# Gate copied out of PSUM by ScalarE, opening loads in another order, and the second mixer's projection units and sample items placed anew

## The diff under test

Three things are altered. First, a gate unit's bank is copied to SBUF (`uo`) by ScalarE, its exponential is taken from that copy, and the bank is then given on; VectorE multiplies the numerators with the copy. For A the sum of numerators is written in place into `accO`. For B ScalarE's copy of `ps_o` goes away, and VectorE multiplies directly from `ps_o`. Second, the opening loads are issued in another order, with waits on units of the lead (x tiles 2 and 3) and on one rope unit later than before (tiles 4 to 7). Third, in B the units of the next tile come as RBQ, BV, BQ, BK, BQ, BQ, BKT instead of RBQ, BK, BV, BKT, BQ, BQ, BQ, the first output units one step later, and the sample's B items take 20 steps instead of 16.

```diff
@@ _plan
-            for at, u in ((0, ("RBQ", 0, T + 1, 0)), (0, ("BK", 0, T + 1, 0)), (1, ("BV", 0, T + 1, 0)), (2, ("BKT", 0, T + 1, 0)),
-                          (2, ("BQ", 0, T + 1, 0)), (3, ("BQ", 1, T + 1, 0)), (4, ("BQ", 2, T + 1, 0))):
+            for at, u in ((0, ("RBQ", 0, T + 1, 0)), (0, ("BV", 0, T + 1, 0)), (1, ("BQ", 0, T + 1, 0)), (2, ("BK", 0, T + 1, 0)),
+                          (2, ("BQ", 1, T + 1, 0)), (3, ("BQ", 2, T + 1, 0)), (4, ("BKT", 0, T + 1, 0))):
...
-            for n, at in enumerate((2, 3, 4, 4, 5, 6, 6, 7)):
+            for n, at in enumerate((3, 4, 4, 5, 5, 6, 6, 7)):
                 fill.setdefault(base + at, []).append(("O", 0, T - 1, n))
...
-        unit(b0 + 3 + x, "SHB", x, 0, 0)
-    piece(b0 + 2, "constB")
-    piece(b0 + 8, "rope", "B")
...
-    item = [b0 + 10 + n for n in range(16)]
+        unit(b0 + (0, 1, 2, 4)[x], "SHB", x, 0, 0)
+    piece(b0 + 1, "constB")
+    piece(b0 + 6, "rope", "B")
...
+    item = [b0 + 8 + n * 5 // 4 for n in range(16)]
@@ banks of the units
-        free = [b for b in (turn, 1 - turn) if hold[b] < i]
-        b = free[0]
-        ubank[u], before[u] = b, busy[b]
-        busy[b], turn = u, 1 - b
-        if u[0] in ("G", "BG"):
-            hold[b] = i
+        ubank[u], before[u] = turn, busy[turn]
+        busy[turn], turn = u, 1 - turn
@@ pe_bank
-            if w[0] in ("G", "BG"):
-                e.wait_ge(m_f.sem, m_f.at[(gated(w), "u")])
@@ pe_pv (before the numerators of the next set)
+        elif prev and prev["kind"] == "B":
+            e.wait_ge(m_f.sem, m_f.at[(k, "u")])
@@ act_unit, gate
+            uo = UO[fnum[k] % 2]
+            if fnum[k] >= 2:
+                e.wait_ge(m_mix.sem, fnum[k] - 1)
+            e.copy(out=uo[:, :], in_=bank[:, :]).then_inc(m_ea.sem, 1)
             if fnum[k]:
                 e.wait_ge(m_f.sem, m_f.at[(SETS[fnum[k] - 1], "m")])
-            e.activation(out=eG[:, :], in_=bank[:, :], func=AF.Exp, scale=-1.0).then_inc(m_ea.sem, 1)
+            e.wait_ge(m_ea.sem, m_ea.at[u])
+            e.activation(out=eG[:, :], in_=uo[:, :], func=AF.Exp, scale=-1.0).then_inc(m_ea.sem, 1)
@@ act_main, end of a B set
-                e.copy(out=UO[f % 2][:, :], in_=bankO[:, :]).then_inc(m_ao.sem, 1)
                 e.activation(out=MD[f % 2][:, :], in_=bankD[:, :], func=AF.Identity, bias=esink[:, st["j"]:st["j"] + 1]).then_inc(m_ao.sem, 1)
@@ dve_final, A
-            e.tensor_tensor(out=uo[:, :], in0=bankO[:, :], in1=accO[:, a], op=ALU.add).then_inc(m_f.sem, 1)
+            e.tensor_tensor(out=accO[:, a], in0=bankO[:, :], in1=accO[:, a], op=ALU.add).then_inc(m_f.sem, 1)
             e.tensor_tensor(out=md[:, :], in0=bankD[:, :], in1=accD[:, a], op=ALU.add).then_inc(m_f.sem, 1)
+            e.tensor_tensor(out=uo[:, :], in0=accO[:, a], in1=uo[:, :], op=ALU.mult).then_inc(m_f.sem, 1)
@@ dve_final, B
-        e.tensor_tensor(out=uo[:, :], in0=bankU[ubank[g]][:, :], in1=uo[:, :], op=ALU.mult).then_inc(m_f.sem, 1)
+            e.tensor_tensor(out=uo[:, :], in0=bankO[:, :], in1=uo[:, :], op=ALU.mult).then_inc(m_f.sem, 1)
@@ pool_main
-        e.dma_start(out=xsT, in_=d_xsT.rearrange("p (k n) -> p k n", k=8)).then_inc(m_xs.sem, 16)
         e.dma_start(out=wR, in_=d_wR.rearrange("p (k f) -> p k f", k=8)).then_inc(m_wR.sem, 16)
         for t in range(8):
-            if t >= 4:
-                e.wait_ge(m_un.sem, m_un.at[("RQ", 0, t - 3, 0)])
+            if t == 2:
+                e.wait_ge(m_un.sem, m_un.at[("V", 0, 0, 0)])
+            elif t == 3:
+                e.wait_ge(m_un.sem, m_un.at[("Q", 0, 1, 0)])
+            elif t >= 4:
+                e.wait_ge(m_un.sem, m_un.at[("RQ", 0, t - 2, 0)])
...
-            if t == 2:
+            if t == 1:
+                e.dma_start(out=xsT, in_=d_xsT.rearrange("p (k n) -> p k n", k=8)).then_inc(m_xs.sem, 16)
@@ sp_main
-        for t in range(2):
-            e.dma_start(out=cs[t][:, :], in_=dc["CS"][:, t * 512:(t + 1) * 512]).then_inc(m_cs[t].sem, 16)
+        e.dma_start(out=cs[0][:, :], in_=dc["CS"][:, 0:512]).then_inc(m_cs[0].sem, 16)
         for n in range(2):
             e.dma_start(out=ktab[n].rearrange("p x r f -> p (x r f)"), in_=dc["ktab"][KU[n][2]]).then_inc(m_kt[n].sem, 16)
+        e.wait_ge(m_xT[0].sem, 16)
+        e.dma_start(out=cs[1][:, :], in_=dc["CS"][:, 512:1024]).then_inc(m_cs[1].sem, 16)
```

More of the change, by code:

```diff
@@ L225, in _plan @@
     for x in range(4):
-        unit(b0 + 3 + x, "SHB", x, 0, 0)
-    piece(b0 + 2, "constB")
-    piece(b0 + 8, "rope", "B")
-    piece(b0 + 9, "pn", "B")
-    piece(b0 + 10, "new", "B")
-    unit(b0 + 11, "SNB", 0, 0, 0)
-    item = [b0 + 10 + n for n in range(16)]
+        unit(b0 + (0, 1, 2, 4)[x], "SHB", x, 0, 0)
+    piece(b0 + 1, "constB")
+    piece(b0 + 6, "rope", "B")
+    piece(b0 + 7, "pn", "B")
+    piece(b0 + 8, "new", "B")
+    unit(b0 + 9, "SNB", 0, 0, 0)
+    item = [b0 + 8 + n * 5 // 4 for n in range(16)]
     for g in range(4):
@@ L506, in build @@
         last_step[("B", st["T"]) if st["kind"] == "B" else ("A", st["j"])] = st["i"]
-    ubank, before, hold, busy = {}, {}, [-2, -2], [None, None]
+    ubank, before, busy = {}, {}, [None, None]
     turn = 0
     for i, u in [(-1, u) for u in LEAD] + [(i, u) for i in range(NV) for u in units(i)]:
-        free = [b for b in (turn, 1 - turn) if hold[b] < i]
-        b = free[0]
-        ubank[u], before[u] = b, busy[b]
-        busy[b], turn = u, 1 - b
-        if u[0] in ("G", "BG"):
-            hold[b] = i
+        ubank[u], before[u] = turn, busy[turn]
+        busy[turn], turn = u, 1 - turn
         m_un.add(u)
@@ L540, in count_unit @@
             m_ea.add(u)
+        if kind in ("G", "BG"):
+            m_ea.add((u, "e"))
         if kind == "Q" and j == 0 and T < 4:
@@ L649, in build @@
             else:
-                m_ao.add(k)
                 m_ao.add((k, "d"))
@@ L718, in pe_bank @@
         if w:
-            if w[0] in ("G", "BG"):
-                e.wait_ge(m_f.sem, m_f.at[(gated(w), "u")])
-            elif w[0] in ("K", "BK"):
+            if w[0] in ("K", "BK"):
                 e.wait_ge(m_ea.sem, m_ea.at[w])
@@ L1096, in act_main @@
                 if st["r"] == 0:
-                    e.wait_ge(m_f.sem, m_f.at[(before_d16(st), "uo")])
-                    e.wait_ge(m_f.sem, m_f.at[(before_d16(st), "ud")])
+                    e.wait_ge(m_f.sem, m_f.at[(before_d16(st), "u")])
                 e.wait_ge(m_pv.sem, m_pv.at[i])
@@ L1368, in dve_final @@
             e.wait_ge(m_mix.sem, f - 1)
-        if st["kind"] != "B":
-            e.wait_ge(m_pv.sem, m_pv.at[i])
+        e.wait_ge(m_pv.sem, m_pv.at[i])
         if st["kind"] == "A":
@@ L1374, in dve_final @@
                 e.wait_ge(m_ao.sem, m_ao.at[(("d16", st["j"], 3, st["H"]), "d")])
-            e.tensor_tensor(out=uo[:, :], in0=bankO[:, :], in1=accO[:, a], op=ALU.add).then_inc(m_f.sem, 1)
+            e.tensor_tensor(out=accO[:, a], in0=bankO[:, :], in1=accO[:, a], op=ALU.add).then_inc(m_f.sem, 1)
             e.tensor_tensor(out=md[:, :], in0=bankD[:, :], in1=accD[:, a], op=ALU.add).then_inc(m_f.sem, 1)
-            g = ("G", st["j"], st["T"], 0)
+            e.wait_ge(m_ea.sem, m_ea.at[(("G", st["j"], st["T"], 0), "e")])
             e.wait_ge(m_f.sem, at[(k, "uo")])
+            e.tensor_tensor(out=uo[:, :], in0=accO[:, a], in1=uo[:, :], op=ALU.mult).then_inc(m_f.sem, 1)
+            e.wait_ge(m_f.sem, at[(k, "ud")])
         elif st["kind"] == "F16":
@@ L1382, in dve_final @@
                 e.wait_ge(m_ao.sem, m_ao.at[(("acc", 0, 3, 0), "d")])
[L1383 to L1387, removed]
+            accOr, accDr = [acc.rearrange("p (t r x) -> p r t x", t=4, r=4)[:, r] for acc in (accO, accD)]
+            for o, bank, acc in ((accOr.rearrange("p t (m q) -> p t m q", q=4), bankO, accOr),
+                                 (md[:, :].rearrange("p (t m q) -> p t m q", t=4, q=4), bankD, accDr)):
+                e.tensor_tensor(out=o, in0=bank[:, :].rearrange("p (q t m) -> p t m q", q=4, t=4),
+                                in1=acc.rearrange("p t (m q) -> p t m q", q=4), op=ALU.add).then_inc(m_f.sem, 1)
+            e.wait_ge(m_ea.sem, m_ea.at[(("G", 0, r, 1), "e")])
             e.wait_ge(m_f.sem, at[(k, "uo")])
-        else:
-            g = ("BG", st["j"], st["T"], 0)
-            e.wait_ge(m_ao.sem, m_ao.at[k])
-        e.wait_ge(m_ea.sem, m_ea.at[g])
-        e.tensor_tensor(out=uo[:, :], in0=bankU[ubank[g]][:, :], in1=uo[:, :], op=ALU.mult).then_inc(m_f.sem, 1)
-        if st["kind"] == "B":
+            uo3 = uo[:, :].rearrange("p (t x) -> p t x", t=4)
+            e.tensor_tensor(out=uo3, in0=accOr, in1=uo3, op=ALU.mult).then_inc(m_f.sem, 1)
+            e.wait_ge(m_f.sem, at[(k, "ud")])
+        else:
+            e.wait_ge(m_ea.sem, m_ea.at[(("BG", st["j"], st["T"], 0), "e")])
+            e.tensor_tensor(out=uo[:, :], in0=bankO[:, :], in1=uo[:, :], op=ALU.mult).then_inc(m_f.sem, 1)
             e.wait_ge(m_ao.sem, m_ao.at[(k, "d")])
-        else:
```

(3 more changed lines are left out.)

## The program it belongs to

```python
h = x @ w_in                                  # 1024 -> qa ka va ga (512 each), qb (512), kb vb (128 each), gb (512)
qa, ka, qb, kb = rope(...)                    # first 16 of the 64 dims of each head
# mixer A: 8 heads; band of 128 keys at dilations 1, 4, 16, the three merged by their denominators
oa = sum_d num_d / sum_d den_d
# mixer B: 8 query heads, 2 kv heads, band of 128, a learned sink added to the denominator
ob = num / (den + exp(sink))
mix = concat(oa * silu(ga), ob * silu(gb))    # silu(g) = g / (1 + exp(-g))
y = layer_norm(alpha * x + mix @ w_o)
```

## The kernel as it stood

| | before |
|---|---|
| median of 3 runs | 1083.06 us (1082.3 to 1088.04) |
| profiled execution's own time | 1091.87 us |
| its span, slowest core (core 2) | 1090.2 us, mean granted clock 0.888 |
| the other cores | 1059.3 us at 0.906 (core 1) to 1081.3 us at 0.897 (core 4) |
| PE busy | 852.4 us (78%) |
| DVE busy | 652.2 us (60%) |
| ACT busy | 569.6 us (52%) |
| PE share of the chain that ended last | 47% |

### One profiled run, no edit

One profiled execution on the slowest core, in us unless ns is written; L12 is line 12 of the kernel. 1 busy time (PEld: TensorE's weight loads), 2 busy tenths in 40 slices (PEclk: granted clock), 3 DMA queues, 4 the chain that ended last, 5 costly groups with the idle time before them and its releaser, 6 DMA issues.

```text
span 1090.2 us, 24781 instructions; the slowest of 8 cores (1059.3 to 1090.2 us)
## 1 busy us (share of the span) xinstructions
PE 852.4 (78%) x8788; PEld 493.5 (45%) x8788; DVE 652.2 (60%) x1314; ACT 569.6 (52%) x902; POOL 50.8 (5%) x78
## 2 busy tenths in 40 slices
PE   2487779858788797688787976898897976879765
PEld 1354546536456456464464543444443534344322
DVE  1145465755766666667464563466746767676786
ACT  0144257535556464575666555466655444546562
POOL 2000000210001010010000000000000000000000
PEclk9889989869889799898797799999998888879898
DMA  9967541766684976673440317124322555432333
GB/s 146 169 136 144 113 95 43 113 100 124 142 112 79 140 104 150 114 110 91 98 123 10 75 29 188 46 75 127 101 97 78 154 139 127 106 80 103 119 113 141
DMA packets 132211, 118.64 MB, mean 109 GB/s; under 512 B 60556, under 2 KB 113564, under 8 KB 130172
## 3 DMA queue, kind: packets, MB, share of 16 engines
q1 hardware_dynamic: 101468, 92.19, 31.7%
q0 software_dynamic: 30624, 24.88, 18.0%
HBM read 107.35 MB, written 33.64 MB: 129 GB/s over the span
## 4 chain that ended last, share of the span: by engine, by line
PE 47%; DVE 15%; DMA 14%; issue 11%; ACT 9%; SPq 3%; DVEq 1%; ACTq 0%; POOL 0%; POOLq 0%
PE ps_u L843 18%; PE ps_u L855 8%; PE ps_u L850 7%; PE ps_o L915 5%; PE scores L879 4%; PE ps_d L931 3%; ACT arena L1043 3%; DMA arena<-arena 2%; DVE arena L1358 2%; DMA pkva<-arena 2%; DMA t_q<-arena 2%; DMA arena<-wA 2%; DMA arena<-ca 2%; DMA t_v<-arena 2%; DVE arena L1398 1%
## 5 line engine op out<-in xcount | busy, mean ns | idle before, releaser
L843 PE MATMUL ps_u<-xT_sb,arena 128*128 128x512 bf16 x1024 | 275.3, 418 | 57.3 <-DMA xT_sb<-xT 16.6
L1043 ACT ACTIVATE arena<-scores 128x1024 bf16<-128x1024 f32 (+1 forms) x236 | 239.5, 1018 | 92.1 <-PE scores L879 91.3
L1358 DVE TENSOR_TENSOR arena<-arena 128x1024 bf16<-128x1024 bf16 (+1 forms) x236 | 161.0, 683 | 174.3 <-ACT arena L1043 172.2
L855 PE MATMUL ps_u<-arena,xT_sb 128*128 128x128 bf16 x2560 | 173.0, 231 | 47.8 <-DVE arena L1184 29.9
L855 PEld LDWEIGHTS ps_u<-arena,xT_sb 128*128 128x128 bf16 x2560 | 160.9, 104 | 61.2 <-issue 57.7
L843 PEld LDWEIGHTS ps_u<-xT_sb,arena 128*128 128x128 bf16 x1024 | 99.8, 105 | 188.8 <-issue 109.8
L915 PE MATMUL ps_o<-arena 128*64 128x128 bf16 (+1 forms) x1616 | 104.4, 247 | 49.1 <-DVE arena L1358 28.2
L850 PE MATMUL ps_u<-arena 128*128 128x512 bf16 x512 | 124.1, 394 | 22.3 <-DVE arena L1418 10.5
L879 PE MATMUL scores<-arena 64*128 64x128 bf16 (+1 forms) x1616 | 112.6, 258 | 18.3 <-DMA arena<-arena 10.3
L1036 ACT ACTIVATE arena<-ps_u 128x512 f32<-128x512 f32 x64 | 38.3, 598 | 152.7 <-PE ps_u L843 152.4
L915 PEld LDWEIGHTS ps_o<-arena 128*64 128x64 bf16 x1616 | 57.9, 115 | 118.0 <-issue 112.7
(11 more groups left out here) (147 smaller groups left out, 745.1 us busy)
## 6 DMA issues: line engine op xcount, KB each, us to landing
arena<-ca SPq DMA_DIRECT2D x48, 256.0 KB, 7.2
arena<-x SPq DMA_DIRECT2D x21, 512.0 KB, 5.4
y<-arena SPq DMA_DIRECT2D x21, 512.0 KB, 3.0
xT_sb<-xT POOLq DMA_DIRECT2D x8, 1024.0 KB, 16.5
pkva<-arena SPq DMA_DIRECT2D x32, 256.0 KB, 3.9
arena<-t_v SPq DMA_DIRECT2D x15, 512.0 KB, 5.6
arena<-ca POOLq DMA_DIRECT2D x48, 128.0 KB, 8.3
xT_sb<-x SPq DMA_DIRECT2D x11, 512.0 KB, 4.8
```

Of the source, the lines that this page charges most:

```text
L843: mm = e.matmul(bank[:, :], lhsT=w[:, kc, c:c + 128], rhs=rhs, start=(kc == 0), stop=(kc == 7))
L855: mm = e.matmul(bank[:, r * 128:(r + 1) * 128], lhsT=xT[:, T, kc, r * 128:(r + 1) * 128], rhs=w[:, kc, c:c + 128], start=(kc == 0), stop=( ...
L1043: e.activation(out=pT[i % 2][:, :, lo:], in_=scores[i % 2][:, :, lo:], func=AF.Exp, scale=0.125).then_inc(m_ex.sem, 1)
L1358: e.tensor_tensor(out=p, in0=p, in1=m, op=ALU.mult).then_inc(m_mk.sem, 1)
```

## Expected

The prediction took TensorE, busy 852 of 1090 us, as the bound. Opening -8 + 2, B's order -10, B's gate -5 and mixer A -2 gave -23 us, about -20 after clock loss: 1063 us, range 1046 to 1079 us.

## Measured

Change in run time: +0.7%.

| | before | after |
|---|---|---|
| median | 1082.2 us (20 runs) | 1088.83 us (20 runs) |
| ratio after to before | | 1.007, 95% interval 1.0051 to 1.0088 |
| spans of the eight cores, profiled execution | 1059.3 to 1090.2 us | 1067.3 to 1089.0 us |

A forecast was written before the change was run, and what follows sets the result against it.

The forecast's parts named there:

- V, put ahead of K, was to save 10 us of its 19.1 us wait: Mixer B: V, needing no rope chain, goes second and K two units later; 10 us saved, the rest returning as other waits.
- B's waits only change their names: Mixer B, in the counter-case of about 1099 us: the new order saves nothing; chance 0.08 for slower by over 0.5%.
- 8 us less for the first scores: Opening: with x tiles 2 and 3 held back, small rope-row copies land earlier, taking 8 us of a 10.3 us wait.
- 2 us given back: Opening: x tile 7 comes one rope unit later, which may give back 2 us.
- The gate copy in B was put at -5 us: Mixer B: VectorE's 54.4 us wait for ScalarE's numerators copy goes away, and TensorE's 6.2 us bank wait shrinks; 5 us saved.
- The gate copy in mixer A was put at -2 us: Mixer A: 18.6 us more ScalarE copying, but two unit banks no longer block behind a gate; net -2 us.
- the fear that this would delay the score exponentials in full: Mixer A, counter-case: the extra copy precedes score exponentials at 32 sets, adding 18.6 us; chance 0.08 for slower by over 0.5%.
- The clock: Whole kernel: a denser TensorE may be granted a lower clock, losing a few us, so -20 us instead of -23 us.

## Review

### Why the prediction was wrong

The forecast was 1063 us, within 1046 to 1079 us, faster by about 20 us. The kernel took 1088.8 us against 1082.2 us before, a ratio of 1.007 (1.0051 to 1.0088). **The main cause is the new order of the projection units in mixer B.** Left as the only part of B's new placement, it makes the kernel 1090.6 us (1.0068 of the time before, 1.0032 to 1.0103); with the old placement in B and the rest of the change kept the kernel takes 1076.6 us (0.9935 of the time before, 0.9903 to 0.9968). B itself, from its first to its last score exponential in the mean of the eight cores, then takes 411.3 us and 397.7 us. It is not the only cause: with the old order alone put back, and the later output units and the spread sample items kept, the kernel takes 1083.9 us (1.0009, 0.9969 to 1.0049), so those two cost about 0.7% by themselves, 4.5 us of it behind the last exponential.

- **The step that failed: V, put ahead of K, was to save 10 us of its 19.1 us wait.** The reasoning was that V needs no rope chain. But the wait was for a bank, not for V's data. Two banks go round in turn, so whichever unit comes third waits for VectorE to finish the five operations on the rope rows in the first bank. In one tile this wait was 3.11 us for V with the old order and 3.11 us for Q with the new; in all of B 22.5 us and 21.6 us on one core, 22.1 us and 20.6 us in the mean of eight. The prediction's own counter-case ("B's waits only change their names") held, and more than that.
- **What it left out: K's bank became a second wait.** VectorE's products for K's rope had stood right behind those of the rope rows, so one wait paid for both. Moved two steps later they stand behind whatever VectorE is doing: in one tile two layer-norm products of 1.28 us and a mask of 0.68 us. There K's matmuls and ScalarE's copy of K were done 2.4 us before VectorE reached K's products. The output unit that comes next on that bank waited 2.20 us there, and output units waited 10.2 us for it in all of B; TensorE's idle time in B rose by 10.6 us. In the changed kernel itself, where the output units stand later, Q and sample units wait for K's bank instead, 6.3 us on one core. The page of the Trainium skill "PSUM — Partial Sum Buffer", section "Engine vs sequencer instructions", says that VectorE's queue is strictly first in, first out. By that rule K's products can't pass the layer-norm products ahead of them, and the trace agrees, with the 2.4 us in which K was ready and they stood behind longer instructions.
- **The tail was not in the sum at all.** Behind the last score exponential the changed kernel needs 48.1 us instead of 42.1 us. With only the sample's items, projections and output unit back at their old steps it needs 43.5 us; with only the prompt's output units back, 48.4 us. So the sample's later steps make it. In the changed kernel the sample's layer norm stands one step later, its row buffer goes back later, and the next rows of x come about 3 us too late; with the prompt's output units back that wait shrinks to 0.9 us, but the sample's layer-norm products then stand ahead of the last mask, which comes 3.1 us later behind the last exponential. What each of these costs by itself was not separated. The same spreading made B 3.5 us shorter (410.3 us against 413.8 us), so it neither helped nor hurt the whole by an amount these runs can tell.
- **The opening: 8 us less for the first scores, 2 us given back.** Measured: the first score exponential comes 9.9 us earlier (43.5 us against 53.4 us), and 4.0 us of it are gone by the 18th. The wait of the scores for the small copies is gone, as forecast. That the net of 5.9 us meets the forecast's 6 us is in part luck, as both terms were too small. The price was not a late x tile either: no wait for one is in the trace from there on, while up to the 18th exponential one V unit waits 5.2 us for VectorE's rope operations in the mean of the cores, against 2.5 us before, and Q units wait 2.5 us for a second copy by ScalarE, against 0.2 us before.
- **The gate copy in B was put at -5 us and is worth nothing.** Over the whole run VectorE's product had waited 61.9 us for ScalarE's copy of the numerators; it now waits 64.2 us for the gate's exponential, so the wait only changed its releaser. TensorE no longer waits for a bank that the gate holds (7.5 us in B in the mean of the cores), but 8.8 us for `ps_o`, which this product now releases. With the old placement and the gate copy B took 397.7 us, against 399.0 us before.
- **The gate copy in mixer A was put at -2 us, and the runs don't contradict it.** ScalarE's busy time rose by 18.1 us (18.6 us forecast), and the fear that this would delay the score exponentials in full did not come true: from the first exponential to B's first the kernel takes 577.8 us with the copy and 582.3 us with the gate as before and all else changed, a difference within the spread of the cores. From the 18th exponential to B's first, V and K units no longer wait 4.7 us for a bank held by a gate, and TensorE's idle time is 78.7 us against 80.3 us. The whole with the gate as before has a ratio of 1.0058 (1.0022 to 1.0094), which can't be told from that with the copy, so no gain is shown either.
- **The clock:** 3 us had been set aside because a denser TensorE may be granted a lower clock. No run shows that it is: over the whole run the mean granted clock is 0.90 before, in the changed kernel and with the old placement, and in B 0.91 in each of them. Over the eight cores the mean span with the old placement fell by 9.0 us while the idle time fell by 10.1 us (231.1 to 221.0 us), so about 1 us of it was lost. The loss of the changed kernel needs no clock to explain it, though in the tail the granted clock was 0.76 against 0.83, and TensorE was busy 1.2 of the 6.0 us longer there.

By parts, without B's placement, the forecast would have been -6 - 5 - 2 = -13 us plus a few lost, and 7 us were measured (0.65%). The placement was entered at -10 us and is worth about +14.6 us (1.007 - 0.9935 = 0.0135, of 1082 us). Not settled is why the order costs 13.6 us of B where its idle time rose by 10.6 us (TensorE's busy time rose by the other 3 us at the same granted clock of 0.91), and how outputs, samples and order act together. Put back alone the order gives back 0.6% of the whole and the samples nothing, while all three together give back 1.35%. In B the single steps back (-4.6 us for the outputs, -12.2 us for the order, +3.5 us for the samples) add up to -13.3 us, against -12.6 us for all at once.

### What to carry to other kernels

Where units share PSUM banks in turn, as here, a wait for a bank belongs to the place in the turn, not to the unit that suffers it: swapping units renames it, so ask who empties the bank that the third unit needs, and when. Two readers that stood next to each other on VectorE cost one wait; pulled apart, the second queued behind whatever lay between, so before moving a unit list what its reader will stand behind. And when work is spread over more steps near the end, check the ring of buffers it gives back and what lies between the last set and the last output, since little work is left there to hide a wait.

### What was not expected of the hardware

Holding back two large loads until units of the lead had run, and moving two smaller ones (the sample's x and a second part of the rope constants) behind the first tiles, brought the first score exponential 9.9 us earlier, and no unit behind it waited for an x tile. The median time from issue to landing of the x tiles fell from 16.5 us to 11.4 us on the page. It is a hint that the small copies had been sharing the DMA engines with the tiles; the busy share of those engines from 20 to 40 us was 1.02 before and 0.94 after. No run parts these moves: whether one of the two held-back tiles alone would do was not tried.
